# The closing projection of a three-stage model: the order of its units and of the products of its first units

## The diff under test

The list of units is put in another order: (0,0), (1,0), (2,0), (0,1), (1,1), (2,1), then as before, where (e, i) is the i-th half of job e. The first half of job 2 is summed in `aux[:, 0:S]` and waits until VectorE has read the last head's first transposed tile out of it; its second half adds to it there. The second unit's high products, which stood half ahead of and half behind the first unit's low products, all stand ahead of them. On VectorE the two `out_gain` of the last head stand ahead of the low parts of tiles 8 and 9.

```diff
-Y3_UNITS = [(0, 0), (1, 0), (0, 1), (1, 1)] + [(e, i) for e in range(2, KT) for i in range(2)]
+Y3_UNITS = [(e, i) for i in range(2) for e in range(3)] + [(e, i) for e in range(3, KT) for i in range(2)]
...
+        def space(job):
+
+            return aux[:, 0:S] if job == BASE[5] + 2 else pair[bank(job)][:, :]
...
                 if first and job >= 2:
-                    pe.wait_ge(pair_free[bank(job)], job // 2)
+                    if job == BASE[5] + 2:
+                        pe.wait_ge(ht_read, 2 * MH - 1)
+                    else:
+                        pe.wait_ge(pair_free[bank(job)], job // 2)
...
-                acc = pair[bank(job)]
+                acc = space(job)
...
             def first_pair(u, layer, hi, lo, slots=tuple(range(KT)), last=True, free=None, between=None, begun=0,
-                           acc=None):
+                           acc=None, ahead=KT // 2):
...
-                for k in range(KT // 2):
+                for k in range(ahead):
                     high_products(u + 1, k, hi, slots[k])
                 for k in range(KT):
                     pe.wait_ge(op_ready, OP0[layer] + k + 1)
...
-                for k in range(KT // 2, KT):
+                for k in range(ahead, KT):
                     high_products(u + 1, k, hi, slots[k])
...
-            first_pair(BASE[5], "y3", o_hi, o_lo, HI_SLOT, last=False, free=scan_read, between=turn_last)
+            first_pair(BASE[5], "y3", o_hi, o_lo, HI_SLOT, last=False, free=scan_read, between=turn_last, ahead=KT)
             for n, (e, i) in enumerate(Y3_UNITS):
-                if n == 2:
+                if n == 3:
...
-                elif 3 <= n < 2 * KT - 2:
+                elif 2 <= n < 2 * KT - 2:
...
-                src = aux[:, 0:S] if job == BASE[3] else pair[bank(job)][:, :]
+                src = aux[:, 0:S] if job == BASE[3] else space(job)
...
+            for i in range(2):
+                out_gain(LAST, i, aux[:, i * S:(i + 1) * S])
             for k in range(8, 10):
                 y_low(k)
-            for i in range(2):
-                out_gain(LAST, i, aux[:, i * S:(i + 1) * S])
```

## What the kernel has to compute

```python
y_m = mlstm_branch(m_x, ...) * jax.nn.silu(m_z)          # 4 heads of 256 channels
y = jnp.concatenate([y_pool, y_m], axis=-1)              # 1024 x 2048
h = h + jnp.einsum('bse,ed->bsd', y, w_out[l])           # the closing projection
return rms_norm_2(h, norm_out_g)
```

## Baseline

| | us |
|---|---|
| median of the timed runs | 1798.26 |
| the profiled execution: its own time | 1797.83 |
| its span in the profile | 1796.0 |
| TensorE busy in the span | 1744.1 (97%) |
| VectorE, ScalarE, GpSimd busy | 1002.6, 622.5, 443.4 |
| first matmul of the closing projection | at 1596.66 |
| VectorE gates the third head (two `out_gate`) | 1614.32 to 1617.56 |
| VectorE then makes the low parts of tiles 8 and 9 | 1617.60 to 1622.17 |
| VectorE's two `out_gain` of the last head | 1622.20 to 1624.80 |
| VectorE's idle time for TensorE before each sum of a later job | 15.7 to 15.9 |
| norm scale of the residual (`rstd_f`): load issued, wait for it over | 1636.52, 1644.53 |

### One profiled run, no edit

The page is one execution under the profiler, slowest core; times in us unless marked ns, Lnnn a source line. Parts: engine busy times, 40 slices in busy tenths (PEclk is TensorE's granted clock), DMA queues, the critical chain, the costliest instruction groups (busy, mean ns, idle before and its releaser), DMA issues.

```text
span 1796.0 us, 21064 instructions
## 1 busy us (share of the span) xinstructions
PE 1744.1 (97%) x8312; PEld 1415.8 (79%) x8312; DVE 1002.6 (56%) x1237; ACT 622.5 (35%) x804; POOL 443.4 (25%) x288
## 2 busy tenths in 40 slices
PE   8999999999999999999899999999999999889997
PEld 6888888887788888887788766777778778777885
DVE  7343335434677776777684665234454367787223
ACT  5110012224555665556512200000025666571002
POOL 4323332332201011110033222223233222213330
PEclk9999999999999999999999999999999999999999
DMA  5122131141010111110532211121223313226112
GB/s 208 36 71 71 48 129 48 47 164 47 24 36 1 36 36 36 36 36 1 199 112 83 70 36 35 65 76 36 72 77 123 118 48 118 91 98 233 47 35 94
DMA packets 40673, 133.69 MB, mean 74 GB/s; under 512 B 5516, under 2 KB 5900, under 8 KB 40320
## 3 DMA queue, kind: packets, MB, share of 16 engines
q1 hardware_dynamic: 40288, 131.83, 20.7%
q10 hardware_dynamic: 288, 0.52, 0.1%
HBM read 100.61 MB, written 31.59 MB: 74 GB/s over the span
## 4 chain that ended last, share of the span: by engine, by line
PE 43%; DVE 6%; ACT 2%; issue 1%; DMA 0%; DVEq 0%; SPq 0%; ACTq 0%
PE pair L780 30%; PE aux L1167 2%; PE pair L1274 1%; PE pair L846 1%; DVE o_lo L1762 1%; PE pair L1259 1%; PE aux L1218 1%; PE aux L1138 1%; PE aux L1230 1%; PE aux L1287 1%; PE aux L1141 1%; PE pair L1287 1%; DVE state L2243 1%; PE aux L1210 1%; DVE opb_lo L1762 1%
## 5 line engine op out<-in xcount | busy, mean ns | idle before, releaser
L690 POOL CAST w_hi<-w_raw 128x1024 fp32r<-128x1024 f32 x106 | 115.3, 1087 | 1159.1 <-issue 1159.1
L780 PE MATMUL pair<-op_hi,w_hi 128*128 128x512 f32 x990 | 312.2, 397 | 0.0
L780 PE MATMUL pair<-op_lo,w_hi 128*128 128x512 f32 x990 | 305.4, 390 | 0.0
L780 PE MATMUL pair<-op_hi,w_lo 128*128 128x512 f32 x990 | 305.4, 390 | 0.0
L692 POOL TENSOR_TENSOR w_lo<-w_raw,w_hi 128x1024 fp32r<-128x1024 f32 x106 | 265.7, 2506 | 8.5
L780 PEld LDWEIGHTS pair<-op_hi,w_hi 128*128 128x128 f32 x990 | 185.3, 188 | 48.8 <-issue 11.9
L780 PEld LDWEIGHTS pair<-op_lo,w_hi 128*128 128x128 f32 x990 | 186.3, 188 | 39.1
L780 PEld LDWEIGHTS pair<-op_hi,w_lo 128*128 128x128 f32 x990 | 186.1, 188 | 38.9
L1762 DVE TENSOR_TENSOR pt_lo<-pair,pt_hi 128x1024 fp32r<-128x1024 f32 x58 | 71.0, 1224 | 62.8 <-ACT pt_hi L1515 59.6
L1515 ACT ACTIVATE pt_hi<-pair 128x1024 fp32r<-128x1024 f32 x58 | 59.5, 1027 | 123.9 <-issue 86.9
L989 PE MATMUL pair<-opb_hi,w_hi 128*128 128x512 f32 x256 | 101.0, 395 | 0.0
(11 more groups left out here) (357 smaller groups left out, 3082.9 us busy)
## 6 DMA issues: line engine op xcount, KB each, us to landing
w_raw<-weight_units SPq DMA_DIRECT2D x106, 512.0 KB, 3.4
xf<-y_dram SPq DMA_DIRECT2D x12, 512.0 KB, 4.5
x_dram<-xa SPq DMA_DIRECT2D x8, 512.0 KB, 5.9
xc<-x_dram SPq DMA_DIRECT2D x8, 512.0 KB, 5.1
x_dram<-xc SPq DMA_DIRECT2D x8, 512.0 KB, 2.9
y_dram<-y_d SPq DMA_DIRECT2D x8, 512.0 KB, 2.7
mz_dram<-y_d SPq DMA_DIRECT2D x8, 512.0 KB, 2.9
bm_b<-bm_dram SPq DMA_DIRECT2D x8, 512.0 KB, 4.8
```

The lines of the kernel that those rows point to most:

```text
L690: pool.tensor_copy(w_hi[:, u % 2, :], w_raw[:, u % 3, :]).then_inc(w_hi_done, 1)
L780: mm = pe.matmul(acc[:, cols], w, x[:, kx, cols], start=(first and k == 0 and n == 0), stop=(last and k == KT - 1 and n == 2))
```

## A guess before measuring

TensorE was taken to bound the closing projection, except where low products catch up with VectorE. Gains of 3.6 and 1.8 us sum to 5.4, 1798.3 to 1792.9; predicted 1793.0 us, range 1790.8 to 1796.0.

## Measured

The kernel needs nearly the same time, 0.4% less.

The changed kernel takes 1792.59 us (median of 7 runs, 1790.93 to 1794.92), the kernel before in the same rounds 1798.98 us (1796.94 to 1803.04). The ratio is 0.996, 95% interval 0.995 to 0.997: 6.4 us less by the medians.

A forecast was written before the change was run, and what follows sets the result against it.

The forecast's parts named there:

- The first unit (the first 48 matmuls) ends where it did, with 16 high products of the second unit done inside its stall; 3.6 us.: Closing projection, first unit: still ends near 1615.1; 16 second-unit high products fill its stall, so the second unit ends 3.6 us sooner.
- The third unit's low products no longer wait for the last low part, that of tile 15; 1.8 us.: Closing projection, third unit: low products took 5.46 us instead of 3.7, awaiting a low part at 1637.71; gain 1.8 us.
- The low products of tiles 8 to 15 begin about 7.3 us later.: After 48 matmuls with ready operands, these low products begin near 1640.2, behind the last low part at 1637.71.
- Both parts add up to 5.4 us.: Whole kernel: gains of 3.6 and 1.8 us reach the end and sum to 5.4 us, 1798.3 to 1792.9.
- The conditions hold with little to spare.: Third unit: weights split by 1619.82, gain freeing the side bank ends near 1619 to 1620; both needed at 1622.0.
- The sixth unit's weights might come late.: Weights wanted at 1654.5 instead of 1660.1; if pushed 7 us later, TensorE waits, the win is gone, time about 1799.
- VectorE's row of work: VectorE makes low parts one by one; the change doesn't move the eighth, at 1614.29; the last came at 1637.71.

## Afterwards

### Why the prediction was right, and what it lacked

The prediction was 1793.0 us; measured were 1792.59 us, against 1798.98 us before. The main cause is that TensorE, which bounds the closing projection, no longer waits for VectorE's low parts: such waits were 3.4 us in the trace before and are none in the trace after. With the pairs of matmuls that the waits had broken off, the two rows of 16 low products that had caught up with VectorE took 7.26 and 5.46 us before, and take 3.64 and 3.63 us after. The ready matmuls that now stand ahead of those rows had to run anyway.

- *The first unit (the first 48 matmuls) ends where it did, with 16 high products of the second unit done inside its stall; 3.6 us.* Right: the first unit ended 18.47 us after the first high product before, 18.40 us after, and the second unit's remainder shrank by 3.7 us.
- *The third unit's low products no longer wait for the last low part, that of tile 15; 1.8 us.* Right in the trace. With the unit order and the early gains, but the high products still in two halves, the second stall was gone, and the kernel was 2.9 us faster than before (1.4 to 4.5).
- *The low products of tiles 8 to 15 begin about 7.3 us later.* They began 5.7 us later, mostly because the transposes ahead of them were 1.44 us shorter. With tile 15's low part 0.6 us later too, that left 0.2 us behind it, not the 2.5 us forecast; tile 15's own products come some 3 us later still, so nothing waited.
- *Both parts add up to 5.4 us.* The sum holds for the whole change, but the first part needs the second. With the high products in one row and the old unit order the kernel was 2.2 us faster (0.7 to 3.8; 2.5 us by the trace). Its second unit ended 5.3 us sooner, but the next one then ran up against tile 15's low part, and all that was won is the 2.6 us by which that part happened to come sooner. The times alone don't show this: the two parts' own 2.2 and 2.9 us make 5.1 us, which the noise doesn't separate from the whole change's 6.4 us.
- *The conditions hold with little to spare.* Right. The third unit's weights were split at 1623.86 and the first of VectorE's two gains was over near 1622.9, where TensorE wanted both at 1624.5. With the gains put back behind the low parts of tiles 8 and 9, TensorE waited 2.67 us for the side bank and the kernel took 1796.03 us.
- *The sixth unit's weights might come late.* They did: GpSimd's split began about 1.6 us late for them. It ended 4.6 us before TensorE wanted them, so it cost nothing.

The step that was short is the sum itself: it had no term for TensorE's clock. By the traces the gain is 7.0 us, not 5.4. Of the difference, 1.44 us are the 16 transposes, 3.10 us long at a granted clock of 0.53 before and 1.66 us at 1.00 after; the granted clock of that stretch stood in the trace before. The rest, about 0.2 us, is spread over the stretches. This term isn't as sure as the waits. In two profiles of the kernel before the clock fell there, in two other kernels with the same stall ahead of the transposes it didn't. By the medians the gain is 6.4 us, between the sum without that term and the trace's 7.0.

VectorE's row of work was taken for fixed, which was nearly true for this change (tile 15's low part 41.7 us after the first high product instead of 41.0), but by luck of where GpSimd's splits of the weights fell. In kernels in which they fell elsewhere it ended at 38.3 to 38.8 us. Holding one split back in the kernel before, and nothing else, brought the low parts of tiles 10 to 13 from 7.10 us to 5.01 (one profile). The Trainium skill, in "SBUF — State Buffer", section "Who interferes with whom", says that a VectorE instruction with two SBUF inputs contends with a GpSimd instruction that reads SBUF, and calls the port pair that they share an exclusive lock. The trace agrees: before the change, the low part begun at 1628.08, during GpSimd's subtraction (1627.05 to 1630.32), took 3.32 us instead of 1.23, and so ended 1.08 us after it.

### What to carry to other kernels

When two waits stand in one row of work, removing the first alone may only lengthen the second: ask what sets the end of each, and move the work so that something with ready operands stands at both. Before adding up waits, look at the granted clock of the stretch behind them, and give its loss a term with a chance, not a certain one. An engine's row of work that seems fixed can change when another engine's instructions slide along it: here it ended anywhere from 38.3 to 41.8 us.

### What the runs showed of the hardware

- TensorE's granted clock fell to half (1.2 GHz) behind broken-up work. Before the change it did so for about three us behind four short gaps (0.5 to 0.7 us each) within 7.3 us (busy 4.96 of 7.26 us), in two profiles. With VectorE's gains put behind two low parts, one gap of 2.67 us was followed by 4.51 us at a mean of 0.62. With the fourth weight split held back, a gap of 2.79 us was followed by 6.0 us at 0.50. The same broken-up row as before the change (busy 4.74 of 6.84 us) was followed by the full clock in the changed kernel with its high products in two halves, and in the kernel with the held-back split. What decides between the two in one execution was not found, and no run kept TensorE busy through the stall without moving useful work there.
- The time of one execution goes with its mean granted clock: in the 29 timed runs of the kernel before, from 1795.35 us at 0.995 to 1802.01 us at 0.992, a straight line through them all falls by 0.94 us per 0.001 of the clock and accounts for about half of the scatter. The means of the two timed sets differ little in clock (0.9933 before, 0.9937 after), which at that slope is 0.4 us of their difference. That isn't apart from the change: the fall over the transposes alone, 3.10 us at 0.53, is 0.0008 of the mean.
- GpSimd is slowed too where VectorE is first: its cast of the weights took 2.11 us in the run with one row of high products alone, where it began just behind the start of VectorE's second gating instruction (1.24 us, unhindered), and 1.04 us in the kernel before, where it began first and the second gating instruction took 1.98 us.
